# Moving splits, skip products and carry products from VectorE to GpSimd, with three blocks reordered

**Profile.** One profiled execution on the slowest core, in us unless ns is written; L12 is line 12 of the kernel. 1 busy time (PEld: TensorE's weight loads), 2 busy tenths in 40 slices (PEclk: granted clock), 3 DMA queues, 4 the chain that ended last, 5 costly groups with the idle time before them and its releaser, 6 DMA issues.

```text
span 1457.0 us, 18622 instructions
## 1 busy us (share of the span) xinstructions
PE 1426.1 (98%) x7575; PEld 820.1 (56%) x7575; DVE 592.2 (41%) x1149; ACT 405.9 (28%) x601; POOL 63.5 (4%) x50
## 2 busy tenths in 40 slices
PE   6999999999999999999999999999999999999998
PEld 6898888777778873444444444444444444433443
DVE  6779788787778552112121121211112111111111
ACT  5766666556535441010110110001011010101110
POOL 5110000111100000000000000000000000000000
PEclk9999999999999999999999999999999999999999
DMA  7455444654563969999999999999999999999996
GB/s 248 153 186 177 155 138 161 196 160 160 173 244 131 379 261 423 428 428 427 429 428 430 428 429 428 429 429 428 429 428 429 428 429 428 429 428 429 428 427 287
DMA packets 74001, 491.27 MB, mean 337 GB/s; under 512 B 5265, under 2 KB 8977, under 8 KB 49377
## 3 DMA queue, kind: packets, MB, share of 16 engines
q1 hardware_dynamic: 71280, 487.57, 82.8%
q10 hardware_dynamic: 2160, 2.62, 0.6%
q0 software_dynamic: 512, 0.43, 0.2%
HBM read 488.93 MB, written 1.07 MB: 336 GB/s over the span
## 4 chain that ended last, share of the span: by engine, by line
PE 80%; DMA 10%; DVE 6%; ACT 2%; issue 2%; DVEq 0%; ACTq 0%; SPq 0%
PE ps L1929 26%; PE ps L1967 13%; PE ps L1590 7%; PE ps L1857 7%; PE ps L1592 7%; PE ps L1591 7%; DMA regions<-in_w_up 6%; PE ps L1577 4%; PE ps L1909 4%; DMA regions<-in_w_gate 3%; DVE regions L1165 2%; DVE splits L1019 2%; PE ps L1804 1%; ACT splits L706 1%; PE ps L1937 1%
## 5 line engine op out<-in xcount | busy, mean ns | idle before, releaser
L1929 PE MATMUL ps<-regions,sig 128*64 128x512 f32 x2048 | 463.4, 594 | 4.5 <-DMA regions<-in_w_gate 4.2
L1929 PEld LDWEIGHTS ps<-regions,sig 128*64 128x64 f32 x2048 | 141.9, 137 | 277.1 <-issue 259.5
L1967 PE MATMUL ps<-regions,tmp 128*64 128x512 f32 x1024 | 225.1, 592 | 0.0
L1590 PE MATMUL ps<-splits,regions_r 128*128 128x512 f32 x512 | 205.8, 402 | 1.9 <-DVE regions_r L1012 1.7
L1592 PE MATMUL ps<-splits,regions_r 128*128 128x512 f32 x512 | 200.1, 391 | 0.0
L1591 PE MATMUL ps<-splits,regions_r 128*128 128x512 f32 x512 | 199.8, 390 | 0.0
L706 ACT ACTIVATE splits<-halves 128x1024 fp32r<-128x1024 f32 x152 | 159.1, 1056 | 100.2 <-PE ps L1592 83.4
L1019 DVE TENSOR_TENSOR splits<-halves,splits 128x1024 fp32r<-128x1024 f32 x132 | 166.0, 1262 | 46.5 <-ACT splits L706 45.1
L892 ACT ACTIVATE work<-work 128x512 f32<-128x512 f32 x32 | 20.1, 629 | 475.4 <-DVE work L1517 475.4
L1967 PEld LDWEIGHTS ps<-regions,tmp 128*64 128x64 f32 x1024 | 71.8, 137 | 131.9 <-issue 129.5
L1857 PEld LDWEIGHTS ps<-craw,regions 128*128 128x128 f32 x1024 | 119.2, 192 | 25.6 <-issue 25.2
(11 more groups left out here) (299 smaller groups left out, 1186.3 us busy)
## 6 DMA issues: line engine op xcount, KB each, us to landing
regions<-in_w_gate SPq DMA_DIRECT2D x64, 2048.0 KB, 29.7
regions<-in_w_up SPq DMA_DIRECT2D x64, 2048.0 KB, 28.0
regions<-in_w_down SPq DMA_DIRECT2D x64, 2048.0 KB, 30.9
halves<-in_w_in SPq DMA_DIRECT2D x48, 1024.0 KB, 5.2
halves<-in_w_br_b SPq DMA_DIRECT2D x8, 1024.0 KB, 5.1
halves<-in_w_mem_kv SPq DMA_DIRECT2D x8, 1024.0 KB, 5.0
halves<-in_w_br_a SPq DMA_DIRECT2D x4, 1024.0 KB, 7.5
halves<-in_w_br_c SPq DMA_DIRECT2D x4, 1024.0 KB, 7.5
```

Of the source, the lines that this page charges most:

```text
L1590: pe.matmul(out, lhs[0], rhs[0], start=start, stop=False, skip_group_check=True)
L1929: last = pe.matmul(ps[64 * h:64 * h + 64, bank, :], xgT[:, 4 * k + c], eslots[slot][:, c, h * NB:(h + 1) * NB], start=(k == 0 and c == 0), ...
L1967: last = pe.matmul(ps[64 * h:64 * h + 64, D_BANK, :], actT[:, c, 64 * k:64 * k + 64], eslots[slot][:, c, h * NB:(h + 1) * NB], start=False ...
```

**Starting point.**

| | before |
|---|---|
| median of three (lowest to highest) | 1459.19 us (1459.15 to 1459.35) |
| the profiled execution, time / span | 1459.15 us / 1457.0 us |
| granted clock of TensorE | 1.00 |
| busy TensorE / VectorE / ScalarE / GpSimd | 1426.1 / 592.2 / 405.9 / 63.5 us |
| remainders on VectorE (L1019) | 132, 166.0 us |
| remainders on GpSimd (L661) | 20, 48.3 us |
| skips (L1026) / carries (L1034) on VectorE | 4, 7.0 us / 2, 2.4 us |

**Task.**

```python
h = rms_norm(x, norm_mix[l])
proj = h @ w_in[l]
q_a, k_a, v_a, z, xbc, dt_raw, q_x, gate_logits = jnp.split(proj, IN_SPLITS, axis=-1)
y_a = chunk_attention(q_a, k_a, v_a, a_q_gain[l], a_k_gain[l], a_rel_bias[l])
...
y_c = memory_attention(q_x, mem, norm_mem[l], w_mem_kv[l], x_q_gain[l], x_k_gain[l])
gates = jax.nn.sigmoid(gate_logits.astype(jnp.float32)).astype(x.dtype).reshape(b, s, N_BRANCH, d)
merged = (gates[:, :, 0] * (y_a @ w_br_a[l])
          + gates[:, :, 1] * (y_b @ w_br_b[l])
          + gates[:, :, 2] * (y_c @ w_br_c[l]))
x = x + merged @ w_out[l]
x = x + moe_ffn(...)
```

```python
states = jnp.einsum("bclgn,bcgrl,bclgrp->bcgrpn", bc, decay_to_end, xdt)
...
y = y + d_skip.astype(f32)[:, None] * xs.astype(f32).reshape(b, s, SSM_HEADS, SSM_HEAD_DIM)
yz = y.reshape(b, s, SSM_INNER) * jax.nn.silu(z.astype(f32))
yz = rms_norm(yz.reshape(b, s, SSM_GROUPS, SSM_INNER // SSM_GROUPS), ...)
```

**Patch.** POOL_UNITS loses its exception for the blocks from z 0 to v 1, so GpSimd takes the last of four remainders there too (9 more, 29 in all). The four skip and two carry products move from VectorE's walk to GpSimd's, and to later places in the schedule. The blocks qx 0 and gb 0 change places; the steps that take z 1 and z 2 out of PSUM move one and two units earlier, and the norm of k over its heads three to five units earlier.

```diff
--- before.py
+++ after.py
@@ -50,8 +50,8 @@
 
 
 BLOCKS = ([("xbc", 0), ("xbc", 1), ("q", 0), ("xbc", 2), ("xbc", 3), ("q", 1), ("xbc", 4), ("xbc", 5)]
-          + [("z", 0), ("z", 1), ("k", 0), ("z", 2), ("k", 1), ("z", 3), ("qx", 0)]
-          + [("v", i) for i in range(2)] + [("gb", 0), ("qx", 1)]
+          + [("z", 0), ("z", 1), ("k", 0), ("z", 2), ("k", 1), ("z", 3), ("gb", 0)]
+          + [("v", i) for i in range(2)] + [("qx", i) for i in range(2)]
           + [("bb", 0), ("bb", 1), ("gb", 1), ("bb", 2), ("bb", 3), ("ga", 0)]
           + [("mk", i) for i in range(2)] + [("mv", i) for i in range(2)]
           + [("ba", 0), ("ga", 1), ("ba", 1), ("gc", 0), ("bc", 0), ("gc", 1), ("bc", 1)]
@@ -104,7 +104,7 @@
             i = i // 2
 
         if (name, i) != ("wo", 1):
-            at(4 * n + 4 + {("z", 1): 1, ("z", 2): 2}.get((name, i), 0), "take", name, i)
+            at(4 * n + 4, "take", name, i)
         if name in ("bb", "bc"):
             for h in range(2):
                 at(4 * n + (4 if (name, i) == ("bc", 1) else 5), "merge", name, i, h)
@@ -129,8 +129,8 @@
     for half in range(2):
         for t in range(TT):
             at(z0 + (5, 12)[half] + (1, 2)[half] * t, "factor", half, t)
-            at(z0 - (6, 4)[half] + (1, 3)[half] * t, "skip", half, t)
-        at(z0 + (11, 20)[half], "carry", half)
+            at(z0 + (9, 13)[half] + (1, 4)[half] * t, "skip", half, t)
+        at(z0 + (11, 21)[half], "carry", half)
 
     k0 = z0 + 7
     for u in range(N_UNITS):
@@ -159,7 +159,7 @@
             at(w, "headscale", name, t)
 
     norm_of_heads("q", (z0 + 15, z0 + 18), (z0 + 17, z0 + 19), z0 + 22)
-    norm_of_heads("k", (z0 + 22, z0 + 25), (z0 + 24, z0 + 27), z0 + 29, (z0 + 32, z0 + 35))
+    norm_of_heads("k", (z0 + 21, z0 + 24), (z0 + 23, z0 + 25), z0 + 26, (z0 + 27, z0 + 30))
     mv = first("mv", 0)
     norm_of_heads("kx", (mv + 1, mv + 3), (mv + 2, mv + 4), mv + 5, (mv + 6, mv + 7))
     norm_of_heads("qx", (mv + 5, mv + 7), (mv + 6, mv + 8), mv + 9)
@@ -210,7 +210,7 @@
 
 N_UNITS = GROUPS * TT
 POOL_UNITS = [w for w in range(QUARTERS - 1, UNITS, QUARTERS)
-              if not first("z", 0) <= w < block_end("v", 1) and w < first("ba", 0)]
+              if w < first("ba", 0)]
 SCHED = schedule()
 
 MISC_GROUPS = {"memT": 1, "hT": 1, "headT": 2, "scores2": 2, "probsT2": 2, "values2": 1, "scores": 1, "probsT": 1, "values": 1, "xsT": 1, "dtT": 1, "dt": 1, "cs": 1, "cb": 1,
@@ -659,6 +659,24 @@
                     raw, hi, lo = quarter(w)
                     pool.wait_ge(hi_ready, w + 1)
                     pool.tensor_tensor(lo, raw, hi.bitcast(F32), ALU.subtract).then_inc(lo_ready_pool, 1)
+                elif kind == "skip":
+
+                    half, t = step[1:]
+                    v = xs[t][:, D * half:D * (half + 1)].rearrange("p (h d) -> p h d", d=SSM_DIM)
+                    if t == 0:
+                        pool.wait_ge(sem("xs_copied"), 4 * half + 4)
+                    pool.tensor_tensor(v, v, head_rows[:, 2, 16 * half:16 * half + 16].unsqueeze(2)
+                                       .to_broadcast([P, 16, SSM_DIM]), ALU.mult).then_inc(sem("skip_ready"), 1)
+                elif kind == "carry":
+
+                    half = step[1]
+                    cs = slice(D * half, D * (half + 1))
+                    pool.wait_ge(misc_taken, MISC_AT[("xsT", 4 * half + 3)] + 1)
+                    pool.wait_ge(exp_taken, 1)
+                    pool.tensor_tensor(fx[:, cs].rearrange("p (h d) -> p h d", d=SSM_DIM),
+                                       xdt[0][:, cs].rearrange("p (h d) -> p h d", d=SSM_DIM),
+                                       decays[:, 0, 16 * half:16 * half + 16].unsqueeze(2)
+                                       .to_broadcast([P, 16, SSM_DIM]), ALU.mult).then_inc(sem("carry_ready"), 1)
 
             pool.wait_ge(sem("bias_split"), 5)
             pool.memset(hot_wT, 0.0).then_inc(sem("hot_wT_zero"), 1)
@@ -1017,24 +1035,6 @@
                         raw, hi, lo = quarter(w)
                         dve.wait_ge(hi_ready, w + 1)
                         dve.tensor_tensor(lo, raw, hi.bitcast(F32), ALU.subtract).then_inc(lo_ready, 1)
-                elif kind == "skip":
-
-                    half, t = step[1:]
-                    v = xs[t][:, D * half:D * (half + 1)].rearrange("p (h d) -> p h d", d=SSM_DIM)
-                    if t == 0:
-                        dve.wait_ge(sem("xs_copied"), 4 * half + 4)
-                    dve.tensor_tensor(v, v, head_rows[:, 2, 16 * half:16 * half + 16].unsqueeze(2)
-                                       .to_broadcast([P, 16, SSM_DIM]), ALU.mult).then_inc(sem("skip_ready"), 1)
-                elif kind == "carry":
-
-                    half = step[1]
-                    cs = slice(D * half, D * (half + 1))
-                    dve.wait_ge(misc_taken, MISC_AT[("xsT", 4 * half + 3)] + 1)
-                    dve.wait_ge(exp_taken, 1)
-                    dve.tensor_tensor(fx[:, cs].rearrange("p (h d) -> p h d", d=SSM_DIM),
-                                       xdt[0][:, cs].rearrange("p (h d) -> p h d", d=SSM_DIM),
-                                       decays[:, 0, 16 * half:16 * half + 16].unsqueeze(2)
-                                       .to_broadcast([P, 16, SSM_DIM]), ALU.mult).then_inc(sem("carry_ready"), 1)
                 elif kind == "memnorm":
                     dve.wait_ge(sem("mem_squares"), TT)
                     rstd_here(rs_m, ss_m, D).then_inc(sem("mem_rooted"), 1)
```

**After the run.** The edit cost 0.79% of the run time.

The changed kernel took 1471.16 us (median of four, 1469.20 to 1473.81) against 1459.17 us: 1.0079 of the time before, 95% interval 1.0065 to 1.0092, slower by 12 us. Over all 13 executions the median is 1470.28 us. The profiled execution took 1471.5 us with a span of 1469.7.

What follows compares the result with a forecast made beforehand. The prediction took TensorE to set the pace from about 100 to 245 us, expert weights and matmuls the rest. Its sum was 1459.2 - 0.5 + 0.1 = 1458.8 us, range 1456.2 to 1461.4.

Steps and rivals of the forecast that it cites:

- the collisions and the later remainders: On TensorE's path: remainders 1.2 us later and collisions add back about the 0.5 us taken off; 0.1 in the sum.
- the steady step of 22.38 us: L1796 of consecutive groups starts every 22.38 us; a varying VectorE wait would break that, so VectorE time is worth 0.5 us.
- VectorE was to end about where it was: About 100 to 245 us: VectorE loses about 20 us; stretching adds up to 33 us, likely half.
- The earlier norm of k was said to have room: In the state-space stretch: the earlier k normalisation has room, with no time of its own in the sum.
- The strongest way to the other side: Late GpSimd skips or carries, collisions piling up on VectorE's queue: TensorE waits some 4 us, 1463 us; slower by over 0.2%: 0.11.
- all 33 us of stretching: 15 more GpSimd operations each stretch a VectorE one by 2.2 us, 13 us more on VectorE with about 6 in 40 spare.
- The rest of the program was to stay untouched: Outside about 100 to 245 us: paced by expert weights and matmuls, no change.
- took 0.5 us off: Around 140 us: TensorE really waits 40 - 39.49 = 0.5 us, all that time taken from VectorE can win.

**Why the prediction was wrong.**

The forecast was no change: 1458.8 us, range 1456.2 to 1461.4. The kernel took 1471.16 us, 0.79% slower (interval 0.65 to 0.92%).

The main cause: GpSimd operations that read two SBUF tiles held up VectorE operations that do the same, just ahead of two products (L1302) whose result TensorE's state-space matmuls (L1804, eight units of them) wait for, and the earlier norm of k stood in VectorE's in-order queue ahead of the second of them. TensorE waited 2.5 and 4.2 us where it had not waited before, and behind both waits its granted clock fell from 1.00 to 0.50 for about 6 us of its work. With the norm of k alone at its old place the changed kernel took 1461.73 us. With the engine moves alone the kernel took 1461.68 us, with the moves of place alone 1461.10, beside 1459.70 before.

The step that failed is the price of order: the prediction put the collisions and the later remainders together at about 0.5 us of waiting, and the earlier norm of k at nothing. The runs show 7.4 us of waits and 6.1 us at half clock in their place.

Point by point:

- The prediction took the steady step of 22.38 us between state-space groups as a sign that no wait on VectorE varied there, so that VectorE's time was worth only 0.5 us. Right for time taken away, wrong for time added. The steady step shows that there was no wait. It doesn't show how near one was. That could be read from the timeline before: unit 1's second product L1302 ended at 147.61 us and L1804 began at 148.92, 1.3 us of spare time; unit 7's ended at 214.24, with L1804 at 216.06, 1.8 us. A single GpSimd operation stretches a product by up to 2.2 us. The change delayed the first product by 3.4 us, and 3.4 - 1.3 = 2.1 is the delay of L1804 (2.2).
- VectorE was to end about where it was, 20 us off and about 17 on. As a sum this was on the cautious side: VectorE was 10.4 us less busy (581.8 against 592.2). With 11.0 + 7.0 + 2.4 us of remainders, skips and carries taken away, about 10 us of stretching came on. The sum had no say in the time, as the order did.
- The earlier norm of k was said to have room. Wrong, and the costliest step: it cost about 9 of the 12 us, beside the engine moves. The root of that norm, 2.67 us of small operations with nothing stretched, moved from behind to ahead of unit 7's product, and with it one of the norm's sums, 1.2 us. The moves of place alone made a wait of 0.9 us there; with two stretched operations ahead of the product it was 4.2, as the first of them also held up ScalarE's square of k and the split behind it.
- The strongest way to the other side was late steps and collisions that pile up in VectorE's queue, with TensorE waiting some 4 us: 1463 us. The mechanism was the right one, its condition (all 33 us of stretching) and its price were not: about 10 us were enough for 6.7 us of long waits, since they fell ahead of the two tight products.
- What no step had: the clock. In the profiled execution the waits (2.2, 0.7 and 4.5 us) make 7.4 us of the 13.44 us lost by the fourth group, the half clock 6.1. With useless matmuls put into both long waits the clock stayed at 1.00 there and the loss at that point shrank to 7.97 us; by the router 3.5 us of the gain were left and in the end 1.6 (1469.53 us). So the clock's share of the 12 us stays open between about 1 and 6 us.
- The rest of the program was to stay untouched: it held. The stage lost 13.3 us by the router, the span 12.7.
- The sum itself had a slip: it took 0.5 us off and said that about the same comes back, but added 0.1. With 0.5 it would be 1459.2 us instead of 1458.8, which changes nothing above.

Each group of GpSimd's operations has its wait. With skips and carries back on VectorE at their old places the first wait shrank to 0.4 us and the second stayed (4.25 us, 1467.07 us in all). With the nine remainders back the second shrank to 0.9 us, while GpSimd's products ran closer together and made the first longer (4.9 us, 1470.47 us). ScalarE's exponential for unit 1 ended 1.9 us later in the changed kernel (146.17 instead of 144.28) behind an earlier take of z, but with the takes and the two blocks back at their places the wait of 2.5 us was the same. These two moves cost nothing that shows beside the engine moves: with them 1461.73 us, without them 1461.68, the norm of k at its old place in both. What they do together with the earlier norm was not tested.

TensorE's share fits what the Trainium skill says in TensorE: Matmul & The Clock Gate, section "Terms": the penalty is about the throttled time times the share of pulses held back. TensorE worked at half clock from 151.15 to about 157.4 us; by that rule these 6.3 us cost an estimated 3.1 us. The trace agrees, with 3.11 us behind the first wait.

**What to carry to other kernels.**

Before work goes to GpSimd, or is moved to another place in an in-order queue, list for each product that the bounding engine waits for when it ended and when its user began; that difference, and not VectorE's mean busy share or a steady step, is what may be spent. A GpSimd operation on two SBUF tiles costs a VectorE one of the same kind beside it up to about its own length, however small that one is (here up to 2.2 us), so its time has to be chosen where no tight product follows. A wait of a few us on TensorE must be priced with a stretch at half clock behind it, at some 3 us more in the executions in which the clock falls.

**What of the hardware was not expected.**

- A VectorE operation on 32 elements of each partition (L982) took 2.36 us instead of 0.19 beside a GpSimd remainder in the changed kernel. A sum that reads one tile (L1045) took 1.21 us, as always, beside such a remainder in the kernel with the engine moves alone.
- GpSimd is held up as well: a carry of 2.37 us alone took 7.68 us while VectorE ran operations back to back (the changed kernel with the nine remainders back on VectorE).
- After the same wait of 2.46 us at the same place, the clock fell to 0.50 in one profiled execution (engine moves alone) and stayed at 1.00 in another (norm of k put back). The changed kernel's times spread too: over 13 executions 1468.8 to 1473.8 us at mean clocks of 0.998 to 0.994.
